# A hybrid decoder step: convolution taps on one engine, the output projection in eight K-groups, merged small operations

**Profile.** The page is one execution under the profiler, slowest core; times in us unless marked ns, Lnnn a source line. Parts: engine busy times, 40 slices in busy tenths (PEclk is TensorE's granted clock), DMA queues, the critical chain, the costliest instruction groups (busy, mean ns, idle before and its releaser), DMA issues.

```text
span 1249.1 us, 22365 instructions
## 1 busy us (share of the span) xinstructions
PE 1195.9 (96%) x8760; PEld 1187.1 (95%) x8760; DVE 788.1 (63%) x1070; ACT 486.0 (39%) x613; POOL 259.1 (21%) x324
## 2 busy tenths in 40 slices
PE   8989897798999999999999999999999999999995
PEld 8989887798999999999999999999999999999994
DVE  7699895996656556464564655546455474645655
ACT  7423342444433443333333333333333333333353
POOL 3099999582322000000000000000000000000004
PEclk9999887898999999999999999999999999999998
DMA  9544432244455555554555545555455455455542
GB/s 313 185 156 127 138 103 85 90 160 142 152 174 165 169 162 161 167 168 151 171 164 168 165 139 183 168 162 162 152 178 166 157 165 166 158 168 163 167 135 76
DMA packets 108029, 196.81 MB, mean 158 GB/s; under 512 B 7889, under 2 KB 14673, under 8 KB 107986
## 3 DMA queue, kind: packets, MB, share of 16 engines
q1 hardware_dynamic: 105570, 194.98, 48.5%
q10 hardware_dynamic: 2416, 1.25, 0.4%
HBM read 192.71 MB, written 3.49 MB: 157 GB/s over the span
## 4 chain that ended last, share of the span: by engine, by line
PE 79%; POOL 12%; DVE 4%; issue 3%; ACT 1%; DMA 1%; SPq 0%; POOLq 0%; ACTq 0%
PE bank L1087 27%; PE bank L1089 26%; PE bank L1088 26%; POOL work L432 4%; POOL work L429 2%; POOL one_sq L426 2%; POOL sum_sq L425 2%; DVE wl L699 1%; DMA raw<-in_w_in 1%; POOL work L451 1%; POOL x_sb L501 1%; ACT wh L513 0%; DVE work L784 0%; POOL sum_sq L390 0%; DVE pair L732 0%
## 5 line engine op out<-in xcount | busy, mean ns | idle before, releaser
L699 DVE TENSOR_TENSOR wl<-raw,wh 128x1024 fp32r<-128x1024 f32 x359 | 454.8, 1272 | 392.4 <-ACT wh L513 392.2
L513 ACT ACTIVATE wh<-raw 128x1024 fp32r<-128x1024 f32 x359 | 380.5, 1061 | 693.7 <-PE bank L1089 687.5
L1087 PE MATMUL bank<-xh_sb,wh 128*128 128x288 f32 x1912 | 573.8, 300 | 14.3 <-DVE work L906 5.5
L1088 PE MATMUL bank<-xl_sb,wh 128*128 128x288 f32 x1912 | 568.4, 297 | 0.0
L1089 PE MATMUL bank<-xh_sb,wl 128*128 128x288 f32 x1912 | 566.3, 296 | 0.0
L1087 PEld LDWEIGHTS bank<-xh_sb,wh 128*128 128x128 f32 x1912 | 362.8, 190 | 16.3 <-DVE work L906 5.7
L1089 PEld LDWEIGHTS bank<-xh_sb,wl 128*128 128x128 f32 x1912 | 364.3, 191 | 0.0
L1088 PEld LDWEIGHTS bank<-xl_sb,wh 128*128 128x128 f32 x1912 | 363.4, 190 | 0.6
L1087 PE MATMUL bank<-mh_sb,wh 128*128 128x288 f32 x960 | 285.7, 298 | 0.0
L1088 PE MATMUL bank<-ml_sb,wh 128*128 128x288 f32 x960 | 284.2, 296 | 0.0
L1089 PE MATMUL bank<-mh_sb,wl 128*128 128x288 f32 x960 | 283.1, 295 | 0.0
(11 more groups left out here) (170 smaller groups left out, 528.0 us busy)
## 6 DMA issues: line engine op xcount, KB each, us to landing
raw<-in_w_gate SPq DMA_DIRECT2D x88, 512.0 KB, 3.5
raw<-in_w_up SPq DMA_DIRECT2D x88, 512.0 KB, 3.5
raw<-in_w_down SPq DMA_DIRECT2D x88, 512.0 KB, 3.8
raw<-in_w_in SPq DMA_DIRECT2D x63, 512.0 KB, 3.6
raw<-in_w_out SPq DMA_DIRECT2D x32, 512.0 KB, 3.9
x_sb<-in_x SPq DMA_DIRECT2D x8, 288.0 KB, 6.8
out_y<-x_sb SPq DMA_DIRECT2D x8, 288.0 KB, 2.7
out_a<-g_sb ACTq DMA_DIRECT2D x1, 604.0 KB, 5.8
```

The costliest lines, as they stand in the source:

```text
L513: act.activation(slot(wh, t), slot(raw, t), ACT.Copy).then_inc(hi_ready, 1)
L699: dve.tensor_tensor(slot(wl, t), slot(raw, t), slot(wh, t).bitcast(F32), ALU.subtract).then_inc(lo_ready, 1)
L1087: pe.matmul(banks[n][:, 0:T], W_H[:, k, cols], hi_, start=(first and k == 0), stop=False)
L1088: pe.matmul(banks[n][:, 0:T], W_H[:, k, cols], lo_, start=False, stop=False)
```

**Old kernel.**

- times of the runs: 1250.55, 1248.61, 1248.55 us
- span of the profiled execution: 1249.1 us
- busy: PE, DVE, ACT, POOL: 96%, 63%, 39%, 21%
- mean granted TensorE clock: 0.975
- matmuls: 8760

**Reference program.**

```python
xn = rmsnorm(x, norm_mix_g)
proj = xn @ w_in                                   # 2048 -> 4096, eight strips of 512
a_val, a_gate, p, c_h, c_b, c_c, d_u, d_v = split(proj, 8)
ya = silu(layernorm(causal_dwconv(a_val * sigmoid(a_gate), conv_a_w) + conv_a_b))   # width 31
yb = (trailing_mean(p, windows 2/4/8/16 per group) - p) @ pool_w * pool_scale
yc = c_b * causal_dwconv(c_c * c_h, sconv_w)                                        # width 3
yd = d_u * (tril(W_s) @ layernorm(d_v) + b)        # within chunks of 128 positions
mix = concat of the four, each RMS-normalised per mixer
x = x + mix @ w_out                                # 2048 -> 2048
x = x + (silu(xn2 @ w_gate) * (xn2 @ w_up)) @ w_down, with xn2 = rmsnorm(x)
y = rmsnorm(x, final_norm_g)
```

**Change tried.**

- All 31 taps of the 4 prompt blocks run on DVE, 124 multiply-adds, one list in the order tap by tap, `STEPS[t]` of them in slot t from 16 to 72. POOL multiplies the sample positions' windows (992 elements per block) by the taps in one instruction per block, and DVE sums them (`sample_sum`, slots 17 to 20).
- The output projection has 8 groups instead of 4 strips. Group 0 is strip 0 with mixers B and D (4 tiles), groups 1 to 3 are strips 1 to 3 with B, D and C (6 tiles each), then strip 0 with C and A (4 tiles) and strips 1 to 3 with A (2 tiles each). Each group is added to `x` by `residual`, which makes 32 residual instructions out of 16. The conversion of `x` for the next part (XH on ACT, XL on DVE) comes in the slots 90, 92, 94 and 96 instead of 72, 80, 88 and 96.
- The chain of A (`a_mean`, `a_var`, `a_rms`) moves from slots 48 to 66 to slots 73 to 86, since A is first read by tile 88 instead of 68; C is first read by tile 72.
- Pooling works level by level over all blocks: 4 sums instead of 10, and merged heads.
- Norms: ACT computes 1/sqrt straight from PSUM with EPS as bias; the reciprocal and L725 are gone, `inv_root` has 3 instructions. The table of this function is loaded where the square root's was, and again in slots 12 and 79.
- Means, products with a broadcast, squares and high parts are done for 4 or 2 blocks in one instruction. The work of POOL between slots 16 and 89 is gone, except for the window products.
- Strip 0 is copied out of PSUM by ACT unscaled, in slot 7; the first norm's matmul goes from after tile 5 to after tile 6, and is one matmul over a sum that POOL makes alone (15 additions).
- In each DVE slot the reads of PSUM now stand ahead of `lo`, the rest behind it.
- The squares of the new `x` on POOL start with group 4 (tile 89) instead of tile 71; their matmul goes from after tile 99 to after tile 100.
- The last norm is done on DVE over all columns, in five multiplications (4, 4, 4, 2, 2 blocks) with five stores.

```diff
-OUT_ORDER = [MIX_B, MIX_D, MIX_A, MIX_C]
+OUT_GROUPS = [(0, (MIX_B, MIX_D)), (1, (MIX_B, MIX_D, MIX_C)), (2, (MIX_B, MIX_D, MIX_C)), (3, (MIX_B, MIX_D, MIX_C)),
+              (0, (MIX_C, MIX_A)), (1, (MIX_A,)), (2, (MIX_A,)), (3, (MIX_A,))]
-TAPS = {16: 2, 17: 2, 18: 2, 19: 2, 20: 2, 21: 2, 22: 2, 28: 2, 29: 2, 30: 2, 33: 1, 37: 1, 40: 2,
-        42: 1, 43: 2, 44: 2, 45: 1, 46: 1}
+STEPS = {16: 5, 17: 2, 18: 2, 19: 2, 20: 2, 21: 5, 22: 5, 25: 1, 26: 1, 28: 4, 29: 5, 30: 4, 32: 1, 33: 2, 34: 1, 35: 1,
+         36: 2, 38: 1, 40: 2, 41: 1, 42: 5, 43: 5, 44: 5, 45: 3, 46: 5, 48: 4, 49: 1, 50: 5, 51: 1, 53: 4, 59: 1, 60: 5,
+         61: 5, 62: 4, 64: 4, 65: 1, 66: 5, 69: 5, 70: 1, 71: 5, 72: 1}
+YB = [slice(0, 4), slice(4, 8), slice(8, 12), slice(12, 14), slice(14, 16)]
+ROOT_AT = {7: "s1", 35: "b_rms", 38: "d_var", 51: "d_rms", 67: "c_rms", 78: "a_var", 84: "a_rms", T_G0 + 5: "s2"}
...
+                pool.wait_ge(banks_free, use_of(1, b) + 1)
+                if b >= 2:
+                    pool.wait_ge(conv_s_sum, b - 1)
+                pool.tensor_tensor(WINDOWS[b % 2], sample_windows(b), sample_taps(b), ALU.mult).then_inc(conv_s_prod, 1)
...
+            def root(name):
+                act.wait_ge(misc_full, MISC_AT[name] + 1)
+                act.activation(SETS[name in IN_PAIR][1], misc_bank(name)[:, 0:T], ACT.Abs_reciprocal_sqrt,
+                               bias=eps[:, :]).then_inc(root_ready, 1)
...
+            def inv_root(name, dst, k_set=0):
+                _, r, t = SETS[k_set]
+                k = NORM[name]
+                dve.wait_ge(root_ready, k + 1)
+                chain(dve.scalar_tensor_tensor(out=t, in0=r, scalar=-0.5, in1=r, op0=ALU.mult, op1=ALU.mult))
+                dve.scalar_tensor_tensor(out=t, in0=misc_bank(name)[:, 0:T], scalar=EPS, in1=t, op0=ALU.add,
+                                         op1=ALU.mult).then_inc(var_used, 1)
+                dve.wait_ge(var_used, k + 1)
+                chain(dve.scalar_tensor_tensor(out=dst, in0=t, scalar=1.5, in1=r, op0=ALU.add, op1=ALU.mult))
...
+            def conv_steps(n):
+                for i in range(steps_done[0], steps_done[0] + n):
+                    k, b = divmod(i, NG)
+                    src, acc = G[:, b, k:k + SEQ], T1[:, b, 0:SEQ]
+                    if k == 0:
+                        ins = dve.tensor_scalar(acc, src, tap(0, b), v("conv_a_b", b), ALU.mult, ALU.add)
+                    else:
+                        dve.wait_ge(conv_done, i - NG + 1)
+                        ins = dve.scalar_tensor_tensor(out=acc, in0=src, scalar=tap(k, b), in1=acc,
+                                                       op0=ALU.mult, op1=ALU.add)
+                    ins.then_inc(conv_done, 1)
+                steps_done[0] += n
+            def sample_sum(b):
+                ys = T1[:, b, SEQ:].rearrange("p (s r) -> p s r", s=NB)
+                dve.wait_ge(conv_s_prod, b + 1)
+                dve.tensor_reduce(out=ys, in_=WINDOWS[b % 2], axis=mybir.AxisListType.X, op=ALU.add).then_inc(conv_s_sum, 1)
+            def pool_sums(dst, src, width):
+                start = 2 * width - 1
+                dve.tensor_tensor(dst[:, :, start:PL], src[:, :, start:PL], src[:, :, start - width:PL - width],
+                                  ALU.add).then_inc(pool_level, 1)
...
+                if t in GROUP_AT:
+                    g = GROUP_AT[t]
+                    strip = OUT_GROUPS[g][0]
+                    for n in range(NG):
+                        if g >= NG:
+                            dve.wait_ge(banks_free, use_of(S_OUT + strip, n) + 1)
+                        residual(strip * NG + n, strip_block(S_OUT + g, n, t))
+                lo_at(t + AHEAD)
...
+                if t == 73:
+                    dve.wait_ge(conv_done, CW * NG)
+                    dve.wait_ge(conv_s_done, NG)
+                    fold(B_SUM, T1, 6)
+                if t == 75:
                     dve.wait_ge(misc_full, MISC_AT["a_mean"] + 1)
-                    for n in range(NG):
-                        dve.tensor_tensor(T1[:, n, :], T1[:, n, :], misc_bank("a_mean")[:, 0:T],
-                                          ALU.subtract).then_inc(a_cent, 1)
+                    dve.tensor_tensor(T1, T1, over_blocks(misc_bank("a_mean")[:, 0:T]), ALU.subtract).then_inc(a_cent, 1)
...
-                if t == 5:
+                if t == 6:
                     M = into("s1")
-                    pe.wait_ge(const_ready, 4)
+                    pe.wait_ge(const_ready, 5)
                     pe.wait_ge(sums, 1)
-                    pe.matmul(M[:, 0:T], ones_d[:, :], sum_sq[:, :], start=True, stop=False)
-                    pe.wait_ge(x_squares, KD)
-                    pe.matmul(M[:, 0:T], ones_d[:, :], square_of(KD - 2), start=False, stop=False)
-                    pe.matmul(M[:, 0:T], ones_d[:, :], square_of(KD - 1), start=False, stop=True).then_inc(misc_full, 1)
+                    pe.matmul(M[:, 0:T], ones_d[:, :], sum_sq[:, :], start=True, stop=True).then_inc(misc_full, 1)
```

More of the change, by code:

```diff
@@ L684, in _ @@
             last_squares(KD // NG - 1)
-            for i, h in enumerate(PARTS):
-                act.wait_ge(var_ready, len(NORM) + i)
-                act.activation(SETS[0][1][:, h], SETS[0][0][:, h], ACT.Sqrt).then_inc(sd_ready, 1)
+            root("s3")
             act.wait_ge(sums, 3)
@@ new lines, in _ @@
+                if t in (45, 47):
+                    for n in (0, 1) if t == 45 else (2, 3):
+                        dve.wait_ge(banks_free, use_of(4, n) + 1)
+                        dve.wait_ge(misc_full, MISC_AT[f"z{n}"] + 1)
+                        dve.tensor_tensor(T4[:, n, :], misc_bank(f"z{n}")[:, 0:T], T4[:, n, :],
+                                          ALU.mult).then_inc(d_out, 1)
+                if t == 49:
+                    dve.wait_ge(squares, 3)
+                    fold(SQ, SQ, 4)
```

621 lines of the change are left out of this document (256 added, 365 removed).

**Estimate beforehand.** PE bounds the kernel, with 55.9 us lost between tiles 15 and 95. Tile 15 at 60.0, 80 tiles 268.5, stalls 5, then 845.2, end 14.4: together 1193.1, forecast 1193 us, range 1186 to 1214.

**Effect.** The kernel now needs 2.7% less time.

The changed kernel takes 1214.01 us, the median of 4 runs (1213.61 to 1215.47), beside 1248.82 us for the kernel before on the same chip (4 runs, 1248.55 to 1250.55). The ratio is 0.9725, with a 95% interval of 0.9711 to 0.9738: 34.8 us faster, where I had forecast 56, and 0.01 us over the upper end of my range, 1214. The profiled execution, the slowest of the four, has a span of 1213.7 us for its time of 1215.47 and a mean granted clock of 0.987.

The account below looks back on a forecast made before the run.

Parts of the forecast that it names:

- The stage read as recoverable: From 62.1 to 310 us: 1432 matmuls in 247.9 us, where 3.20 us for 24 would give 1859.
- The sum of DVE's work against PE's: Slots 16 to 95: DVE's work 233 us of 268.5, so PE should run nearly without a stop.
- The chain of A: Slots 73 to 86, tight in slot 79 on ACT: a stall of 0.5 us at the matmul of a_rms.
- the end of the projection: Slots 90 to 95: XL and `lo` slow beside POOL, next groups wait for the first residual; 3 us, between 0 and 6.
- Its 15 end near 30 us, when tile 6 does.: Start: POOL's 15 additions finish as tile 6 does, PE no longer waits; gain 2.1 us, bounds 0 and 2.1.
- At 2.4 the products are ready before slots 17 to 20 want them: Slots 16 to 20: POOL's window products at 2.4 us each lose at most 1 us, at 6.3 lose 9; 1.5 taken.
- 28 of 128 columns (12 transposes, 16 spatial products) at 128/288 of it, 6.1 us: Tiles 15 to 95: small matmuls priced by columns from 0.49 us for 288, part of PE's 268.5 us.
- 55.9 us are lost: Tiles 15 to 95: 324.4 us now against 268.5 for PE's work; the loss put to waits, clock and POOL slowing DVE.
- The first: Rival 1, whole kernel: PE bound as in the forecast sum, 1187 to 1202 us; chance 0.60.
- The second: Rival 2: window products, chain of A or projection end late by upper price; 8 to 20 us more, say 1206; chance 0.27.
- The third: Rival 3, tiles 15 to 95: steps keep 0.73 us and `lo` 1.40 with POOL silent, DVE bounds; 1225 us; chance 0.07.
- The fifth: Rival 5, tiles 15 to 95: PE pauses each tile, granted clock stays low; slower, 1400 us if all tiles; chance 0.04.

Follow-up runs that it names:

- busy POOL: Changed kernel with 190 unused multiplications of 256 columns added on POOL behind the window products; 1252.33 us, ratio 1.0012 to the kernel before.
- later norm: Changed kernel with the first stage's norm after tile 8 instead of tile 6, no instruction added or left out; 1207.46 us, ratio 0.9659.
- one block a tile: Changed kernel with one block of spatial products after each of tiles 44 to 47, instead of two after 44 and two after 46; 1208.68 us.
- one bias call: Changed kernel with the spatial gating's bias added by one matmul of 256 columns instead of two of 128, five calls a block; 1209.75 us.

**Why the prediction was wrong in size.**

**What held.** The stage read as recoverable was recovered to a large part, and for the reason given: with POOL silent a step costs 0.40 us, `lo` 1.22, and DVE carries POOL's half of the convolution. The experiment with the busy POOL shows it both ways round (1252 us, as before the change). The sum of DVE's work against PE's held from tile 25 to 43 and from 50 to 83 to 1 us. The chain of A cost 1.0 us instead of 0.5, the two table loads in it 1.28 us each with the next activation 1.30 us after their start, as in the earlier trace rows; the end of the projection 2.4 us of waits instead of 3, with XL at 0.90 us as forecast (0.93). Behind PE's last small matmul there are 11.1 us (13.4 less PE's 2.3), where the earlier trace rows had 15.1 and the forecast 12.1.

**The failed steps.** The mechanism of the gain was right, and three terms of the sum were too small: the finish of POOL's additions, the price of the window products, and the price of the spatial products with their clock. Beside these the step from span to time had the wrong sign. The times of the changed kernel lie 1.7 to 1.8 us above the spans, not 0.5 below, so the sum of 1193.1 stands for a time of some 1195.

1. "Its 15 end near 30 us, when tile 6 does." They end at 34.8. I had priced POOL's additions at "about 1 us"; they take 1.3 each beside DVE's two-input work, 19.6 us for 15, and that price stood in the earlier trace rows, two additions in 2.64 us. The 5 us of error are a wait of 4.0, and with it the granted clock was at the lower level from 34.2 to 41.0 us, which cost 2.4 more. With 1.0 us of the wait near 10 us, which the trace of the later norm didn't have, that is the 7.3 us. The later norm puts tile 15 at 59.9, the forecast's 60.0. The place hung on a finish of one engine and an arrival of another that I put at the same moment, and I took the one value that had no slack in it.

2. "At 2.4 the products are ready before slots 17 to 20 want them, DVE's work there is slowed by some 3 us [...]: nothing lost, 1 us at most." POOL's products took 2.9 to 3.9 us, between the two prices that I had (2.4 and 6.3), and I took 1.5 us, near the low end's consequence; the estimate of 2.2 us was too low as well. The real cost was also counted on the wrong engine: what matters isn't when the product is ready, but that DVE's instructions with two operands in SBUF are held while it runs, 3.4 and twice 2.6 us, 8.7 together where I had some 3. The Trainium skill (GPSIMD Engine Reference, Specifications) says that POOL shares its SBUF interfaces with VectorE, with "contention with DVE instructions in a 2-port perf mode or with two SBUF inputs". The trace agrees: the reads with one operand in PSUM kept 0.42 us beside POOL, `lo` didn't keep its 1.18. PE stood 3.5 us for strip 2 and 1.0 for low parts, and the clock fell; 4.9 us more than I had. With the products on DVE 5.1 us come back. DVE's ten steps of slots 21 and 22, 4 us, also stood ahead of the read of strip 2 for which PE waited; leaving them for later slots might have shortened the same wait and wasn't tried.

3. "28 of 128 columns (12 transposes, 16 spatial products) at 128/288 of it, 6.1 us". The 16 spatial calls of 128 columns take 0.32 to 0.42 us each, not 0.22. With one block behind it a tile takes 5.21 us instead of 3.20, so a block is 2.0 us and all four are 8.0, where I had 4.0. The 12 transposes, priced the same way at 2.6, are 0.11 us each, and gave 1.3 back, 0.4 of it in this stretch. So the calls make 3.6 to 3.7 of the 9.8 us: with the clock up the stretch took 27.7 us, and I had 24.0. The rest is the clock: with two blocks in a row, 3.9 us of thin matmuls without a gap, it was at the lower level for twice 6.8 us, 13.6 us at half pace, though PE never waited. Spread, they leave it up, and 6.1 us come back.

With this goes an error one step earlier: "55.9 us are lost" set every microsecond over 3.20 a tile down as recoverable. The kernel before had the same spatial blocks, two at a time, and the same fall of the clock near 188 us; the change didn't touch them. That clock I had in hand and took for a consequence of waits. One wait did stand there, of 2.0 us just ahead of the first pair, so that trace alone couldn't part the two; the changed kernel's, with no wait, does.

**The rivals.** The first gave 1187 to 1202 and is out. The second, "A queue falls behind in one or two of the three places by its upper price, with the clock behind it", came in part. Of its three places the window products cost 6.4 us, between the 1.5 that I took and the upper price of 9; the chain of A and the end of the projection went as priced. The two other losses lay where no rival looked: at the start, whose bounds were a gain of 0 to 2.1 us, and in the spatial products, which had one price and no bounds. That the time came to lie close to this rival's numbers and to the end of the range is luck. The third, DVE as the bound, is what the busy POOL brings about, and gives 1252, more than the 1225 that I worked out: the losses above come on top there, and `lo` goes to 1.56 and not 1.40. The fifth, the clock at the lower level for good, didn't come: each fall ended within 7 us.

**What stays open.** Why the clock fell at one pair of spatial blocks in some executions and at both in others, with the same instructions, no run tells; nor why behind the same wait of 3.5 us it fell in some and stayed up in one. Why five calls take as long as six isn't settled either.

**What to carry to other kernels.**

Price small matmuls one by one from their own rows in the trace, not by columns, and look there for a granted clock that falls while PE is busy: spreading them cost nothing here and gave 6 us. When work leaves an engine that shares its access to SBUF with the one that is the bound, the gain is what the silence gives back; whatever stays on it should be kept away from the slots in which the other one has no slack. Where one engine's finish and another's arrival fall on the same moment by estimate, move the meeting point if the result isn't needed yet: two tiles later was free and worth 6 us.

**What the runs showed of the hardware.**

- A wait of 4.0 us of PE cost 6.4 us in the changed kernel: the granted clock was at the lower level from 34.2 to 41.0 us, and the products started 0.24 us apart until then. With the same wait it was down for 6.8 us in two other kernels (one block a tile, one bias call), and for 3.4 us in two (windows in four parts, POOL busy again).
- Behind PE's wait of 3.5 us for strip 2 the clock fell in the changed kernel, for 3.4 us, and not in the kernel with the later norm; behind one of 2.5 us in the kernel with windows in four parts it didn't.
- 3.9 us of fp32 matmuls of 128 and 32 columns in a row let the granted clock fall as well, with PE never waiting, at 10 of 12 pairs of blocks; 1.9 us at a time, with a tile between, didn't, in 16 blocks.
- Two DVE instructions of 1024 columns took 5.74 us beside POOL products of 2.9 and 3.9, and 3.34 us when each product was cut into four instructions, though these took 4.3 to 4.7 us together. Beside the parts a multiply-add with scalars and one tensor operand in SBUF took 0.95 us instead of 0.41, while the sums over 992 columns kept their 1.17 and, beside the whole products, the reads of PSUM their 0.42.
- The product of overlapping windows, 992 elements, takes DVE 1.99 us, and a sum over the same number 1.18; POOL takes 2.9 to 3.9.
